# A samples' segment of 512 and 64 columns in a fused decoder trunk, with a rearranged order of work

**Trace summary.** How to read it: one execution, slowest core, us unless ns; L and a number is a source line. 1 busy time by engine, 2 the same in 40 slices (tenths; PEclk the granted TensorE clock), 3 DMA queues, 4 the chain that set the end, 5 groups by cost and what they waited for, 6 DMA issues and landing times.

```text
span 2279.3 us, 34987 instructions; the slowest of 8 cores (2265.8 to 2279.3 us)
## 1 busy us (share of the span) xinstructions
PE 1817.6 (80%) x10596; PEld 925.5 (41%) x10596; DVE 1319.1 (58%) x3121; ACT 976.8 (43%) x1883; POOL 476.9 (21%) x709
## 2 busy tenths in 40 slices
PE   5525888569887987877797878978798889888997
PEld 1222434225565654332254545334344344343343
DVE  7754655435655653556575475756555564656654
ACT  3325344225556543413355355434354455345422
POOL 2230021311222121223310221113122311222110
PEclk9757899779999998888999989999999999999999
DMA  7239546667775655577788557958677767766586
GB/s 155 63 53 186 96 83 102 137 143 127 124 114 93 112 108 88 90 165 182 163 168 198 89 98 153 182 108 141 116 129 129 114 105 133 121 116 107 122 148 120
DMA packets 161461, 283.85 MB, mean 125 GB/s; under 512 B 44144, under 2 KB 99568, under 8 KB 159728
## 3 DMA queue, kind: packets, MB, share of 16 engines
q0 software_dynamic: 59328, 211.84, 56.6%
q1 hardware_dynamic: 101952, 69.78, 10.8%
HBM read 461.08 MB, written 31.72 MB: 216 GB/s over the span
## 4 chain that ended last, share of the span: by engine, by line
PE 47%; DVE 19%; ACT 14%; issue 11%; DMA 6%; SPq 2%; DVEq 1%; ACTq 0%; POOL 0%; POOLq 0%
PE ps L642 13%; PE ps L655 12%; PE ps L2318 7%; PE ps L1828 4%; ACT arena L694 2%; PE ps L2330 2%; PE ps L1498 2%; PE ps L1882 2%; DVE arena L747 2%; DVE arena L795 2%; ACT L711 1%; DMA ret_s<-arena 1%; DMA arena<-wo 1%; DMA y_scr<-arena 1%; DVE arena L1249 1%
## 5 line engine op out<-in xcount | busy, mean ns | idle before, releaser
L642 PE MATMUL ps<-arena 128*128 128x512 bf16 (+1 forms) x3520 | 730.8, 360 | 79.5 <-DVE arena L747 47.1
L642 PEld LDWEIGHTS ps<-arena 128*128 128x128 bf16 x3520 | 342.3, 102 | 386.8 <-issue 149.1
L655 PE MATMUL ps<-arena 128*128 128x512 bf16 (+1 forms) x1760 | 339.7, 348 | 25.0 <-DVE arena L747 19.8
L694 ACT ACTIVATE arena<-ps,consts_sb 128x512 f32<-128x512 f32 (+1 forms) x220 | 157.4, 715 | 405.2 <-PE ps L642 266.9
L655 PEld LDWEIGHTS ps<-arena 128*128 128x128 bf16 x1760 | 170.0, 99 | 170.5 <-issue 42.5
L2318 PE MATMUL ps<-arena 128*128 128x512 bf16 (+1 forms) x960 | 196.3, 356 | 52.7 <-DVE arena L2411 16.1
L747 DVE TENSOR_TENSOR arena<-arena,ps 128x512 bf16<-128x512 f32 (+1 forms) x220 | 127.0, 590 | 168.1 <-ACT arena L711 129.9
L565 POOL DMA_DIRECT2D arena<-wgu x176 | 96.5, 549 | 526.6 <-PE ps L642 315.8
L758 DVE TENSOR_TENSOR x<-x,ps 128x512 f32<-128x512 f32 (+1 forms) x160 | 93.9, 592 | 166.6 <-PE ps L655 166.3
L795 DVE SCALAR_TENSOR_TENSOR arena<-ps,consts_sb,arena 128x511 f32<-128x511 f32 x132 | 98.6, 747 | 133.4 <-ACT arena L694 132.9
L2318 PEld LDWEIGHTS ps<-arena 128*128 128x128 bf16 x960 | 94.3, 101 | 145.3 <-issue 72.9
(11 more groups left out here) (249 smaller groups left out, 2547.1 us busy)
## 6 DMA issues: line engine op xcount, KB each, us to landing
arena<-wgu POOLq DMA_DIRECT2D x176, 512.0 KB, 6.6
arena<-wd POOLq DMA_DIRECT2D x80, 512.0 KB, 6.3
arena<-wc POOLq DMA_DIRECT2D x64, 512.0 KB, 6.1
arena<-wab POOLq DMA_DIRECT2D x40, 512.0 KB, 8.3
arena<-wo POOLq DMA_DIRECT2D x32, 512.0 KB, 7.7
x<-xp SPq DMA_DIRECT2D x8, 1024.0 KB, 13.1
arena<-hg SPq DMA_DIRECT2D x32, 256.0 KB, 6.8
hg_s<-arena SPq DMA_DIRECT2D x32, 256.0 KB, 6.3
```

The lines of the kernel that those rows point to most:

```text
L642: ins = mm(bank(K, use)[:, 0:n], lhsT=w[:, 0 if kind == "G" else 1, k, :], rhs=F.hF[:, k, c0:c0 + n], start=k == 0, stop=k == KT - 1)
L655: ins = mm(bank(K, use)[:, 0:n], lhsT=w, rhs=F.actT[:, j, c0:c0 + n], start=j == 0, stop=j == FH - 1)
L694: nc.scalar.activation(out=cb[:, c0:c0 + n], in_=b[:, 0:n], func=AF.Identity, bias=K.consts[:, cbo + f:cbo + f + 1], scale=K.consts[:, cw2 ...
```

**Timings so far.**

| | before |
|---|---|
| median of 3 runs | 2362.38 us (2284.12 to 2421.32) |
| the profiled execution's own time | 2280.85 us |
| its span, slowest core | 2279.3 us (cores 2265.8 to 2279.3) |
| its granted clock, by core | 0.914 to 0.918 |
| PE / DVE / ACT busy | 80% / 58% / 43% of the span |

**Reference program.**

```python
D_MODEL, SEQ, DEC_BATCH, DEC_SEQ, D_FF = 1024, 2048, 128, 4, 2816

def _conv_ffn(h, buf, w_gate, w_up, conv_w, conv_b, w_down):
    l = h.shape[1]
    gpre = h @ w_gate
    ext = jnp.concatenate([buf.astype(gpre.dtype), gpre], axis=1)
    conv = conv_b + conv_w[0] * ext[:, 0:l]
    for j in range(1, CONV_W):
        conv = conv + conv_w[j] * ext[:, j:j + l]
    y = (jax.nn.silu(conv) * (h @ w_up)) @ w_down
    return y, ext[:, l:]

def _trunk(x, pos, ...):
    for layer in range(2):
        h = _rmsnorm(x, p['norm_mix'][layer])
        y = _ab_mixer(h, ...) if layer == 0 else _hgrn_mixer(h, ...)
        x = x + y
        x = x + _conv_ffn(_rmsnorm(x, p['norm_ffn'][layer]), ...)
    return _rmsnorm(x, p['norm_final'])
```

**Change tried.** The samples' segment is divided into the 512 prompt columns and the 64 sample columns instead of two parts of 288. In its MLPs the sample columns' up product of tile f and gate product of tile f+1 lie side by side in one bank, and ScalarE no longer copies the gate to SBUF for the convolution of the prompt columns, which now goes as in the other segments. The MLPs (1,1) and (2,0) take their banks from four instead of three, and the ab mixers of segments 2 and 3 use bank X where the others use P1. In ab(0) the points stand in another order, and the load of the last slot of `wo` is issued ahead of the first MLP weights instead of behind them. The retention states of the samples are written out through three buffers instead of two, and the return transfer of the S5 outputs comes later in SyncE's program.

```diff
@@ -179,7 +179,7 @@
...
-    return [(0, 288), (288, 288)] if s == SMP else [(0, SEGT)]
+    return [(0, SEGT), (SEGT, NSMP)] if s == SMP else [(0, SEGT)]
@@ -247,7 +247,7 @@
     p += [(("sy", 2), 5), (("ytr", NT - 1), 1), (("last",), 0), (("sy", 3), 5)]
     if s == SMP:
         ru = [(("ru", i), 1) for i in range(NSS)]
-        p += [(("s5s",), 6)] + ru[0:3] + [(("s5y",), 4)] + ru[3:] + [(("rend",), 8), (("ytr", NT), 4)]
+        p += [(("s5s",), 6)] + ru[0:2] + [(("s5y",), 4)] + ru[2:] + [(("rend",), 8), (("ytr", NT), 4)]
     else:
         p += [(("wait",), 16)]
     p += [(("glu", b), 6) for b in range(2 if s == SMP else 1)]
@@ -259,9 +259,9 @@
     def step(t):
         return [("sv", t), ("sb", t)]
 
-    p = [("col0",), ("vg", 0), ("sc", 0)] + step(0) + [("vg", 1), ("o", 0), ("kv", 0), ("sc", 1), ("yt", 0)] + step(1) + [("ye", 0), ("ytr", 0)]
-    p += [("vg", 2), ("o", 1), ("kv", 1)] + step(2) + [("ye", 1), ("yt", 1), ("vg", 3)] + step(3) + [("tab",), ("sc", 2), ("o", 2), ("kv", 2), ("ytr", 1)]
-    p += [("sy", 0), ("sy", 1), ("yt", 2), ("sy", 2), ("last",), ("sy", 3), ("sc", 3), ("ytr", 2)]
+    p = [("col0",), ("vg", 0), ("sc", 0)] + step(0) + [("vg", 1), ("o", 0), ("kv", 0), ("sc", 1), ("yt", 0), ("ye", 0)] + step(1) + [("ytr", 0), ("ye", 1)]
+    p += [("vg", 2), ("o", 1), ("kv", 1)] + step(2) + [("tab",), ("yt", 1), ("vg", 3)] + step(3) + [("sc", 2)]
+    p += [("sy", 0), ("sy", 1), ("ytr", 1), ("sy", 2), ("last",), ("sy", 3), ("o", 2), ("kv", 2), ("sc", 3), ("yt", 2), ("ytr", 2)]
     return p + [("o", 3), ("kv", 3), ("yt", 3), ("ytr", 3), ("wait",), ("glu", 0)]
 
 
@@ -381,10 +381,11 @@
...
+FOUR = ((1, 1), (2, 0))
...
-    return "fgs" if s == SMP else "fg"
-
-
 def point_products(n, x):
 
...
         _, s, l, (kind, *a) = x
-        name = {"G": gate(s), "U": "fu", "D": "fd", "ss": "fss"}.get(kind)
+        name = {"G": "fg", "U": "fu", "D": "fd", "ss": "fss"}.get(kind)
+        fb = FB + (P1,) if (s, l) in FOUR else FB
         if name:
             for ci in parts(s):
-                out.append(((name, s, l, *a, ci), FB[n["F"] % 3]))
-                n["F"] += 1
+                if ci == 0 or kind != "G" or a[0] % FH == 0:
+                    out.append(((name, s, l, *a, ci), fb[n["F"] % len(fb)]))
+                    n["F"] += 1
         return out
     _, stage, s, (kind, *a) = x
 
+    second = X if stage == "ab" and s >= 2 else P1
+
     def p(use):
...
+        out.append((use, (P0, second)[n["P"] % 2]))
         n["P"] += 1
@@ -427,7 +427,7 @@
...
-        out += [(("v", s, a[0]), P0), (("g", s, a[0]), P1)]
+        out += [(("v", s, a[0]), P0), (("g", s, a[0]), second)]
...
-        out += [(("sy", s, a[0], 0), X), (("sy", s, a[0], 1), P1)]
+        out += [(("sy", s, a[0], 0), X), (("sy", s, a[0], 1), P1 if s < 2 else P0)]
...
-        out += [(("glu", s, a[0], mo), (P0, P1, X, Z)[mo]) for mo in range(4)]
+        out += [(("glu", s, a[0], mo), (P0, P1 if s < 2 else Y, X, Z)[mo]) for mo in range(4)]
     elif kind == "out":
         for ci in parts(s):
-            out.append((("out", stage, s, a[0], ci), (P0, P1, Z)[n["o"] % 3]))
+            out.append((("out", stage, s, a[0], ci), (P0, second, Z)[n["o"] % 3]))
...
-        for name in TAKEN[before[0]]:
+        names = ("f_lin",) if before[0] == "fg" and before[4] == 1 else TAKEN[before[0]]
+        for name in names:
...
+
+def sample_gate(K, s, l, f):
+
+    return bank(K, ("fg", s, l, f, 1) if f % FH == 0 else ("fu", s, l, f - 1, 1))[:, 0:NSMP]
 
 
...
-
 def mlp_before(s, l):
     n = MLPS.index((s, l))
     return MLPS[n - 1]
+
+
+def gu_product(K, s, l, f, up, ci, out):
+
+    w = f_slot(K, s, l, "gu", f).rearrange("p (g k n) -> p g k n", g=2, k=KT)
+    c0, n = spans(s)[ci]
+    for k in range(KT):
+        if f == 0 and not up:
+            K.pe.wait_ge(K.S["f_h"], s, l, k, ci)
+        ins = K.nc.tensor.matmul(out[:, 0:n], lhsT=w[:, int(up), k, :], rhs=K.F.hF[:, k, c0:c0 + n], start=k == 0, stop=k == KT - 1)
+    return ins
 
...
         wait_f(K, K.pe, s, l, "gu", f)
-        w = f_slot(K, s, l, "gu", f).rearrange("p (g k n) -> p g k n", g=2, k=KT)
-        for ci, (c0, n) in enumerate(spans(s)):
-            use = (gate(s) if kind == "G" else "fu", s, l, f, ci)
+        up = kind == "U"
+        use = ("fu" if up else "fg", s, l, f, 0)
+        taken(K, use)
+        gu_product(K, s, l, f, up, 0, bank(K, use)).then_inc(S["f_up" if up else "f_gate"](s, l, f, 0), 1)
+        if s == SMP and (up or f % FH == 0):
+            use = (*use[0:4], 1)
             taken(K, use)
-            for k in range(KT):
-                if f == 0 and kind == "G":
-                    K.pe.wait_ge(S["f_h"], s, l, k, ci)
-                ins = mm(bank(K, use)[:, 0:n], lhsT=w[:, 0 if kind == "G" else 1, k, :], rhs=F.hF[:, k, c0:c0 + n], start=k == 0, stop=k == KT - 1)
-            ins.then_inc(S["f_gate" if kind == "G" else "f_up"](s, l, f, ci), 1)
+            nf = f + 1 if up else f
+            if nf % FH or not up:
+                wait_f(K, K.pe, s, l, "gu", nf)
+                ins = gu_product(K, s, l, nf, False, 1, sample_gate(K, s, l, nf))
+                if not up:
+                    ins.then_inc(S["f_gate"](s, l, nf, 1), 1)
+            if up:
+                gu_product(K, s, l, f, True, 1, bank(K, use)[:, NSMP:2 * NSMP]).then_inc(S["f_up"](s, l, f, 1), 1)
     if kind == "D":
         half, mo = a
...
-    cw2 = CL["convw"][0] + (l * 3 + 2) * FT
-    cbo = CL["convb"][0] + l * FT
-    gb, cb = F.gb[f % 2], F.cb[f % 2]
     if f == 0 and mlp_before(s, l) is None:
         K.act.wait_ge(S["x_ss"], 1, last(1))
...
-        if f >= 2:
-            K.act.wait_ge(S["f_conv"], s, l, f - 2, end)
-        K.act.wait_ge(S["f_tap"], 0, l, f, 0)
-        nc.scalar.copy(out=gb[:, 0:2], in_=K.tails[:, l, :, f]).then_inc(S["f_ext"]("halo", l, f), 1)
-        K.act.wait_ge(K.D["conv0_in"], l)
-        nc.scalar.copy(out=F.ext[f % 2][:, :, 0:2], in_=F.bufT[:, f, :].rearrange("p (s j) -> p s j", j=2)).then_inc(S["f_ext"]("in", l, f), 1)
-    for ci, (c0, n) in enumerate(spans(s)):
-        n1 = min(n, SEGT - c0)
-        b = bank(K, (gate(s), s, l, f, ci))
-        K.act.wait_ge(S["f_gate"], s, l, f, ci)
-        if s == SMP:
-            nc.scalar.copy(out=gb[:, 2 + c0:2 + c0 + n1], in_=b[:, 0:n1]).then_inc(S["f_lin"]("copy", s, l, f, ci), 1)
-        if n1 < n:
-            nc.scalar.copy(out=F.ext[f % 2][:, :, 2:6], in_=b[:, n1:n].rearrange("p (s t) -> p s t", t=4)).then_inc(S["f_ext"](l, f), 1)
-            K.act.wait_ge(S["f_ext"], "in", l, f)
-            nc.scalar.copy(out=F.bufT[:, f, :].rearrange("p (s j) -> p s j", j=2), in_=b[:, n1:n].rearrange("p (s t) -> p s t", t=4)[:, :, 2:4]).then_inc(
-                S["f_ext"]("out", l, f), 1)
-            K.act.wait_ge(S["f_ext"], "halo", l, f)
-            nc.scalar.copy(out=K.tails[:, l, :, f], in_=b[:, n1 - 2:n1]).then_inc(S["f_ext"]("tails", l, f), 1)
-        if f >= 2 and ci == 0:
-            K.act.wait_ge(S["f_act"], s, l, f - 2, end)
-        nc.scalar.activation(out=cb[:, c0:c0 + n], in_=b[:, 0:n], func=AF.Identity, bias=K.consts[:, cbo + f:cbo + f + 1],
-                             scale=K.consts[:, cw2 + f:cw2 + f + 1]).then_inc(S["f_lin"](s, l, f, ci), 1)
+    K.act.wait_ge(S["f_gate"], s, l, f, 0)
+    if f >= 2:
+        K.act.wait_ge(S["f_act"], s, l, f - 2, last(s))
+    newest_tap_act(K, F.cb[f % 2][:, 0:SEGT], bank(K, ("fg", s, l, f, 0)), l, f).then_inc(S["f_lin"](s, l, f, 0), 1)
+
+
+def newest_tap_act(K, out, gate, l, f):
+    cw2 = CL["convw"][0] + (l * 3 + 2) * FT
+    cbo = CL["convb"][0] + l * FT
+    return K.nc.scalar.activation(out=out, in_=gate, func=AF.Identity, bias=K.consts[:, cbo + f:cbo + f + 1], scale=K.consts[:, cw2 + f:cw2 + f + 1])
+
+
+def sample_gate_act(K, l, f):
+
+    nc, S, F, s = K.nc, K.S, K.F, SMP
+    b = sample_gate(K, s, l, f)
+    tok = b.rearrange("p (s t) -> p s t", t=4)
+    buf = F.bufT[:, f, :].rearrange("p (s j) -> p s j", j=2)
+    K.act.wait_ge(K.D["conv0_in"], l)
+    if f >= 2:
+        K.act.wait_ge(S["f_conv"], s, l, f - 2, 1)
+    nc.scalar.copy(out=F.ext[f % 2][:, :, 0:2], in_=buf).then_inc(S["f_ext"]("in", l, f), 1)
+    if f % FH:
+        K.act.wait_ge(S["f_up"], s, l, f - 1, 1)
+    else:
+        K.act.wait_ge(S["f_gate"], s, l, f, 1)
+    nc.scalar.copy(out=F.ext[f % 2][:, :, 2:6], in_=tok).then_inc(S["f_ext"](l, f), 1)
+    K.act.wait_ge(S["f_ext"], "in", l, f)
+    nc.scalar.copy(out=buf, in_=tok[:, :, 2:4]).then_inc(S["f_ext"]("out", l, f), 1)
+    newest_tap_act(K, F.cb[f % 2][:, SEGT:W0], b, l, f).then_inc(S["f_lin"](s, l, f, 1), 1)
 
 
...
+        if s == SMP and a[0] % FH == 0:
+            sample_gate_act(K, l, *a)
     if kind == "U":
...
+            sample_gate_act(K, l, f + 1)
     if kind == "D" and a[0] == 1:
         half, mo = a
...
-            conv_s_dve(K, s, l, f)
+        conv_dve(K, s, l, f)
+        if s == SMP and f % FH == 0:
+            conv_s_dve(K, l, f)
...
```

(111 more changed lines are left out.)

3 lines of the change are left out of this document (removed).

**Forecast.** TensorE was taken as near its limit where columns are divided, transfers and VectorE as the chain in the first 540 us. +28, -15, -10, -13 and -6 sum to -16 on 2281: 2265 us, range 2205 to 2335.

**After the run.** The edit saved 1.4% of the run time.

| | before | after |
|---|---|---|
| median of 4 runs each | 2323.25 us (2280.74 to 2421.32) | 2250.36 us (2250.13 to 2326.88) |
| ratio of the undisturbed runs | 1 | 0.9857 (95% interval 0.9835 to 0.9878) |
| profiled execution, span | 2280.85, 2279.3 us | 2250.53, 2248.9 us |

A forecast was written before the change was run, and what follows sets the result against it.

The forecast's parts named there:

- the division costs TensorE 28 us: Samples' columns as 512 and 64: product pairs get slower in gate and up (+10 us), down (+14) and mixers (+4).
- The load of wo: Last slot of wo, waited for 28.71 us behind the first MLP weights, arrives in time when issued ahead: -15 us.
- The third buffer: Retention states: VectorE's 39.3 us of waits for their stores, partly on the chain, fall by about a third: -10 us.
- The new order in ab(0): In ab(0) the tables start earlier and retention work fills the waits for transfers: -6 us.
- The waits before gate and up halved: Samples' MLPs: 50.5 us of product waits halved by mlp(1,1)'s fourth bank and dropped ScalarE gate copies: -13 us.
- The way to the other side: 64-column products near 100 ns, P1's users crowd in ab(2), ab(3): division costs 65 us, 2330 us; slower by over 2%: 0.14.

**Why the prediction was right in its direction and half its size.**

The prediction was 2265 us, 16 us below 2281; measured were 2250 us, 31 below. Its range of 2205 to 2335 us and its likeliest class, within 2%, held. It was a sum of a loss of 28 us and gains of 44. The loss was wrong, and without it the gains alone would have forecast 13 us more than was measured; that the sum came as near as it did is in part luck.

**The main cause.** Most of the gain has nothing to do with the new columns. One kernel had only the changes of order: ab(0)'s points rearranged, the last load of `wo` ahead of the first MLP weights, three buffers for the retention states, the later return transfer, and the samples' S5 outputs one point earlier. Its segment was still cut into 288 and 288, and it took 0.9886 (0.9844 to 0.9928) of the time before; with everything it is 0.9857 (0.9835 to 0.9878). That is 26 us of 33 by the ratios, four fifths. 23 us of it are the first two stages: ab(0) fell from 220.5 to 204.9 us and ab(1) from 312.3 to 304.9 us. In the changed kernel these two are 19.2 us shorter, c(0) 4.4, c(1) 5.6 and ab(2) 7.6, and ab(3) is 5.2 longer. The two intervals overlap, so the times alone do not show the last fifth.

**The step that failed: the division costs TensorE 28 us.** The prediction priced a 64-column product with its own weights at 66 ns, the busy time over the count of a group that runs in fours and eights, and added it to 236 ns for 512 columns. In the changed kernel such a product shows 41 to 44 ns of busy time, and in one unbroken run of sixteen they follow each other every 29 ns. A pair takes 216 + 29 = 245 ns, as two products of 288 did (2 x 123 ns). The division costs TensorE nothing. The kernel before already had that step: in the group of the 66 ns, runs of eight at a granted clock of 1.00 took 0.40 us, a step of 30 ns. Two things made 66 ns of it. A single product lasts 193 ns, and this tail is spread over a short run (50 ns each in the runs of eight); and 56 of the 128 products stood where the granted clock was 0.50 (92 ns each in runs of four). The Trainium skill says in "Perfetto Trace Analysis", in its opening note, that matmul busy time is a bad metric for how close a kernel is to its roofline, because matmuls are pipelined. This trace shows the same for the price of one product: 50 ns of busy time in runs of eight at the full clock against a step of about 29 ns. The skill's "TensorE: Matmul & The Clock Gate", section "Back-to-back issue gap", gives about 60 cycles for up to 64 columns, with an issue floor near 25 ns, and for a stream with weight loads about 81 ns at 128 columns and 131 ns at 512. The 29 ns here lie a little above that floor; the 131 ns at 512 are not borne out, as this trace has 216 ns there with a weight load before each product, and the measurement decides.

**The load of wo: -15 us predicted, the mechanism right, the size about double.** The prediction took 28.71 us from the chain of waits. That is the time from the load's issue to its landing, and TensorE worked in part of it; before the products of this load it stood idle for 7.88 us. With ab(0)'s points put back in the old order and the load left ahead, ab(0) was 7.7 us shorter than before, and in the changed kernel 2.67 us of waiting come back at the next stage's first weights.

**The third buffer: -10 us predicted, 11 measured in its stage.** With two buffers, and with the return transfer and the samples' S5 outputs in their old places, ab(1) was 11.0 us longer and VectorE's wait for the stores 30 to 42 us on the eight cores instead of 12 to 25; the whole kernel rose to 0.9938 (0.9911 to 0.9965) of before, 18 us by the ratios. The three changes were not told apart.

**The new order in ab(0): -6 us predicted, 7.0 measured in its stage.** With the old order put back in the changed kernel ab(0) took 212.8 instead of 205.8 us, and its first gated product started 6.3 us later; the whole was 9 us longer.

**The waits before gate and up halved, -13 us: the waits fell even further, half of the reason did not hold, and the gain was smaller.** In ab(2) they fell from 41 to 14 us. The prediction gave the credit to the fourth bank and to the gate copies that ScalarE no longer makes. With three banks and no copies they were still 36 us: VectorE now holds the gate's bank where ScalarE's copy used to free it. With four banks, the copies and the old parts of 288 they were 15 us. So the fourth bank removed them. It makes ab(2) 10.9 us shorter in the changed kernel, and 5.8 us where the segment is cut into 288 and 288. In ab(3) the same bank is taken from the mixer, whose own products then wait 14.8 us, 9.6 of them for one bank that two uses now share; ab(3) is 5.9 us longer than with three banks, a loss for which the sum had no term. The two stages together leave 5 us of the 13; the whole kernel with three banks took 9 us more by the medians. In all four kernels with four banks in that stage's MLP ab(3) takes 239.3 to 242.2 us, in the four with three banks 234.2 to 236.4. With four banks in ab(2) alone the kernel took 0.9822 (0.9771 to 0.9873) of before.

**The way to the other side** (64-column products near 100 ns, 65 us lost) did not come: their step was 29 ns. Its other half, that the mixers crowd without P1, was seen, in ab(3).

Open: what the division earns by itself. Without it, all else kept, the ratio was 0.9890 (0.9866 to 0.9913), which sets it at about 0.3% with the fourth bank; with three banks no gain was seen on the whole. It shortens c(0) by 4 to 5 us in every pair of kernels, and the reason was not tested. That the fourth bank in ab(3) costs the whole kernel time is likely but not shown, as the intervals with and without it overlap.

**What to carry to other kernels.**

Price a short product from an unbroken run in the timeline at a known granted clock, never from the busy time of short groups: 64 columns with their own weights stepped every 29 ns here, so a split of 512 and 64 cost what 288 and 288 did. A transfer's length on the chain of waits is not what it costs; look at the idle time of the engine that waited for it, and at the next transfer in the same queue. A bank given to one half of an interleaved schedule is taken from the other: count both halves' waits, stage by stage.
